# A Transformer layer pair in fp32: value copies in two pieces, and a reordered stage of stick-breaking and softmax attention

## The diff under test

- Third stage: `skip_rows` is loaded first; the copy of 127 partitions into `dv` is issued as one of 112 and one of 15; GpSimd's subtractions run in chunks 2 to 5 instead of 0 to 3.
- Fourth stage, SWA: the two items of a step write one set of banks, so scores of four heads are issued together; bias and maxima are one VectorE instruction each for four heads (two where the key blocks differ); exponentials, transposes, copies and outputs run one step later than before, with four `probs` and `pT` buffers instead of two. The factor AD ** -0.5 moves into the copy of `aq`, in the second stage.
- Fourth stage, stick-breaking: GpSimd's select comes straight after the tanh (its fill is -1.0), and the affine pass behind it. For units 0 to 7 that pass stays on ScalarE, as the last instruction of its step; for units 8 to 15 it is a VectorE `tensor_scalar` ahead of the scan.

```diff
-                sp.dma_start(dv[1:P, :, :], avsv[0:P - 1, :, P:P + SW]).then_inc(dv_in, 16)
+                sp.dma_start(skip_rows[:, :], a["m_skip"].to_broadcast([P, MW])).then_inc(skip_in, 16)
+                for t0, t1 in ((0, 112), (112, P - 1)):
+                    sp.dma_start(dv[t0 + 1:t1 + 1, :, :], avsv[t0:t1, :, P:P + SW]).then_inc(dv_in, 16)
                 sp.dma_start(dv[0:1, 1:TT, :], avsv[P - 1:P, 0:TT - 1, P:P + SW]).then_inc(dv_in, 16)
-                sp.dma_start(skip_rows[:, :], a["m_skip"].to_broadcast([P, MW])).then_inc(skip_in, 16)
...
-                    if c < TT // 2:
-                        if c == 0:
-                            pool.wait_ge(dv_in, 32)
+                    if 2 <= c < 2 + TT // 2:
+                        if c == 2:
+                            pool.wait_ge(dv_in, 48)
                             pool.wait_ge(dv_ready, 1)
-                        two = slice(2 * c, 2 * c + 2)
+                        two = slice(2 * c - 4, 2 * c - 2)
...
                 def own_mask(u):
-                    pool.wait_ge(st_keep, u + 1)
-                    nc.gpsimd.affine_select(own, own, [[0, 2], [-1, P]], ALU.is_gt, 1.0, 0, 1).then_inc(st_mask, 1)
+                    pool.wait_ge(st_tanh, score_chunks(u)[-1][0] + 1)
+                    nc.gpsimd.affine_select(own, own, [[0, 2], [-1, P]], ALU.is_gt, -1.0, 0, 1).then_inc(st_mask, 1)
...
                 for i in range(NP + 3):
                     if i < NP:
                         stick_scores(i)
-                    pair = swa_pair(i)
-                    if pair:
-                        swa_scores(pair[0])
+                    if swa_pair(i):
+                        swa_scores(i)
                     if 2 <= i < NP + 2:
                         stick_transposes(i - 2)
-                    for m in swa_pair(i - 1):
+                    for m in swa_pair(i - 2):
                         swa_transposes(m)
-                    for m in swa_pair(i - 2):
+                    for m in swa_pair(i - 3):
                         swa_outputs(m)
-                    if pair:
-                        swa_scores(pair[1])
                     if i >= 3:
                         stick_outputs(i - 3)
...
                 def keeps(u):
-                    act.wait_ge(st_tanh, g + 1)
+                    act.wait_ge(st_mask, u + 1)
                     x = keep[:, u % 2, :, 0:c + w]
                     nc.scalar.activation(x, x, ACT.Identity, scale=-0.5, bias=half_col).then_inc(st_keep, 1)
...
                     if i < NP:
                         tanhs(i)
+                    if i < 2:
+                        late_squares(TT - 2 + i)
+                    before = swa_pair(i - 1)
+                    if before:
+                        swa_exps(before[0])
                     if 2 <= i:
                         copy_products(i - 2)
-                    if i < NP:
+                    if before:
+                        swa_exps(before[1])
+                    for m in swa_pair(i - 2):
+                        copy_probs(m)
+                    if i < LATE_KEEP:
                         keeps(i)
-                    for m in swa_pair(i - 1):
-                        copy_probs(m)
-                    if i < 2:
-                        late_squares(TT - 2 + i)
-                    for m in swa_pair(i):
-                        swa_exps(m)
...
-                    nc.vector.scalar_tensor_tensor(sc[:, j, :, P * b0:2 * P], scores_of("swa", m)[:, :, P * b0:2 * P], AD ** -0.5,
-                                                   alibi[:, j::PAIRS, P * b0:], ALU.mult, ALU.add).then_inc(swa_bias, 1)
-                    nc.vector.tensor_reduce(nmax[:, m % SLOTS_A, :], sc[:, j, :, P * b0:], AX.X, ALU.max, negate=True).then_inc(swa_nmax, 1)
+                    nc.vector.tensor_tensor(sc[:, i % 2, :, :, lo:2 * P], made[:, :, :, lo:], two_heads(slopes, i)[:, :, :, lo:],
+                                            ALU.add).then_inc(swa_bias, 2)
+                    nc.vector.tensor_reduce(nmax[:, slot:slot + 2, :], sc[:, i % 2, :, :, lo:], AX.X, ALU.max, negate=True).then_inc(swa_nmax, 2)
...
+                def late_keeps(u):
+                    x = keep[:, u % 2, :, 0:P * (u // 2 + 1)]
+                    dve.wait_ge(st_mask, u + 1)
+                    nc.vector.tensor_scalar(x, x, -0.5, 0.5, ALU.mult, ALU.add).then_inc(st_keep_late, 1)
...
                     if i >= 4:
                         stick_result(i - 4)
-                    if swa_pair(i - 3):
-                        swa_results(swa_pair(i - 3))
-                    pair = swa_pair(i)
-                    if pair:
-                        swa_maxima(pair[0])
+                    if swa_pair(i - 4):
+                        swa_results(swa_pair(i - 4))
+                    if swa_pair(i):
+                        swa_maxima(i)
                     if 1 <= i <= NP:
+                        if i - 1 >= LATE_KEEP:
+                            late_keeps(i - 1)
                         product(i - 1, 0)
-                    if pair:
-                        swa_maxima(pair[1])
-                    if 1 <= i <= NP:
                         product(i - 1, 1)
```

More of the change, by code:

```diff
@@ L468, in _ @@
                         nc.scalar.copy(ak[:, 0, rows], ps[:, b, :]).then_inc(ak_ready, 1)
-                        nc.scalar.copy(aq[:, 0, rows], ps[:, b + 1, :]).then_inc(unit_free[v % 4], 1)
+                        nc.scalar.mul(aq[:, 0, rows], ps[:, b + 1, :], AD ** -0.5).then_inc(unit_free[v % 4], 1)
                     elif chunks[c][0][0] == "sz":
@@ L478, in _ @@
                             ins = nc.scalar.mul(dict(aq=aq, sq=sq, sk=sk)[kind][:, j, rows], ps[:, b + g, :],
-                                                SD ** -0.5 if kind == "sk" else 1.0)
+                                                1.0 if kind == "sq" else SD ** -0.5)
                         ins.then_inc(unit_free[v % 4], 1)
@@ L971, in build @@
         prod_T = at("stick_products_T", 1536, 2, 2 * TT, P)
-        pT = at("swa_probs_T", 20992, 2, 4, P)
-        sc = at("swa_scores", 39440, PAIRS, 2, ROW)
-        probs = at("swa_probs", 30208, 2, 2, ROW)
+        pT = [at(f"swa_probs_T{i}", f, 4, P) for i, f in enumerate((20992, 21504, 25088, 25600))]
+        sc = at("swa_scores", 39440, 2, 2, 2, ROW)
+        probs = [at(f"swa_probs{i}", f, 2, ROW) for i, f in enumerate((30208, 30728, 41496, 42016))]
         sq_d = at("late_h_sq", 48048, MD)
@@ L977, in build @@
         nmax, esum, rden = (col[:, 228 + 16 * i:244 + 16 * i].rearrange("p (b e) -> p b e", e=2) for i in range(3))
-        st_z, st_tanh, st_keep, st_mask, st_scan, st_pv, st_out = (
-            sem(f"st_{n}") for n in ("z", "tanh", "keep", "mask", "scan", "pv", "out"))
+        st_z, st_tanh, st_mask, st_keep, st_keep_late, st_scan, st_pv, st_out = (
+            sem(f"st_{n}") for n in ("z", "tanh", "mask", "keep", "keep_late", "scan", "pv", "out"))
+        LATE_KEEP = NM // 2
         swa_qk, swa_bias, swa_nmax, swa_exp, swa_pv, swa_out = (
@@ L1016, in build @@
         for i in range(NP):
-            score_sets += [("stick", g) for g, _, _ in score_chunks(i)] + [("swa", m) for m in swa_pair(i)]
+            score_sets += [("stick", g) for g, _, _ in score_chunks(i)] + ([("swa", i)] if swa_pair(i) else [])
         def scores_of(kind, n):
@@ L1022, in scores_of, with two_heads, alike @@
             return ps[:, first:first + 2, :]
+        def two_heads(x, i):
+            first, second = 2 * i % PAIRS, (2 * i + 1) % PAIRS
+            return x[:, [first, second][0]:(second + 1 if second > first else None):second - first]
+        def alike(i):
+            return key_blocks(2 * i // PAIRS) == key_blocks((2 * i + 1) // PAIRS)
         with nc.Block() as block:
@@ L1075, in scores_read @@
                         before, m = score_sets[t - 2]
-                        pe.wait_ge(st_tanh if before == "stick" else swa_bias, m + 1)
+                        if before == "stick":
+                            pe.wait_ge(st_tanh, m + 1)
+                        else:
+                            pe.wait_ge(swa_bias, 2 * m + 2)
                 def stick_scores(u):
@@ L1085, in stick_scores, with swa_scores @@
                                              start=True, stop=True).then_inc(st_z, 1)
[L1087 to L1095, removed]
+                def swa_scores(i):
+                    scores_read("swa", i)
+                    for m in swa_pair(i):
+                        n, j = m // PAIRS, m % PAIRS
+                        lo = P * (n - 1) if n else 0
+                        for e in range(2):
+                            rows = slice(64 * e, 64 * e + 64)
+                            own = 0 if (2 * j + e) // 3 == e else 1
+                            nc.tensor.matmul(scores_of("swa", i)[:, e, 256 * (m % 2) + P * key_blocks(n)[0]:256 * (m % 2 + 1)],
+                                             aq[rows, j, P * n:P * (n + 1)], ak[rows, own, lo:P * (n + 1)],
```

(74 more changed lines are left out.)

## The program it belongs to

```python
def swa_branch(q, k, v, sinks):        # 6 heads of 64, window 128, ALiBi, one sink per head
    scores = einsum("bnqkgd,bnskd->bnkgqs", qb, kk) * AD ** -0.5
    scores = where(valid, scores + alibi, -inf)
    probs = softmax(concatenate([scores, sink], -1))[..., :-1]
    return einsum("bnkgqs,bnskd->bnqkgd", probs, vv)

def stickbreak_branch(q, k, v):        # 4 heads of 64, blocks of 128 queries
    z = einsum("bhqd,bhsd->bhqs", qb, kh) * SD ** -0.5
    log_keep = where(strict, log_sigmoid(-z), 0.0)          # strict: key before query
    suffix = cumsum(log_keep, reverse=True) - log_keep
    a = where(strict, exp(log_sigmoid(z) + suffix), 0.0)
    return einsum("bhqs,bhsd->bhqd", a, vh)

# the layer: y = [mlstm * silu, swa * silu, stick * silu] @ w_out, then a gated residual
```

## Baseline

| | us |
|---|---|
| median of three timed runs | 1177.31 |
| profiled execution | 1167.9 |
| its span, slowest core (core 1) | 1166.1 |

### Profiler output for the unedited kernel

One profiled execution on the slowest core, in us unless ns is written; L12 is line 12 of the kernel. 1 busy time (PEld: TensorE's weight loads), 2 busy tenths in 40 slices (PEclk: granted clock), 3 DMA queues, 4 the chain that ended last, 5 costly groups with the idle time before them and its releaser, 6 DMA issues.

```text
span 1166.1 us, 16555 instructions; the slowest of 8 cores (1152.8 to 1166.1 us)
## 1 busy us (share of the span) xinstructions
PE 1018.0 (87%) x6755; PEld 872.7 (75%) x6755; DVE 616.9 (53%) x1167; ACT 359.7 (31%) x657; POOL 189.1 (16%) x287
## 2 busy tenths in 40 slices
PE   2799999999998096878769998699999699999897
PEld 2378998789995094666548877398889478999897
DVE  3744222364611065867695562699979942136521
ACT  3343232425422066777432242300000234010001
POOL 1000000000000053830060000028883000000000
PEclk9899999999998587999969999699999788999999
DMA  9644232222320200000280019143037400789930
GB/s 299 225 155 171 73 109 69 95 98 94 107 57 17 54 7 1 1 1 1 73 256 1 1 56 310 72 153 137 1 132 270 154 1 1 261 286 340 343 130 19
DMA packets 24818, 134.97 MB, mean 116 GB/s; under 512 B 4040, under 2 KB 5911, under 8 KB 19495
## 3 DMA queue, kind: packets, MB, share of 16 engines
q1 hardware_dynamic: 24231, 133.37, 33.1%
q10 hardware_dynamic: 288, 0.54, 0.1%
q0 software_dynamic: 224, 0.01, 0.1%
HBM read 131.80 MB, written 0.52 MB: 113 GB/s over the span
## 4 chain that ended last, share of the span: by engine, by line
PE 29%; DVE 14%; DMA 5%; issue 2%; ACT 1%; SPq 0%; DVEq 0%; ACTq 0%
PE ps L1566 8%; PE ps L1753 7%; DVE relu_dots L2251 4%; PE ps L1989 3%; DMA weight_ring<-in_up 3%; PE ps L1892 3%; DMA own_rope_tables<-in_own_rope 2%; DVE conv_T L2322 2%; PE ps L1963 2%; DVE conv_sums L2322 2%; PE ps L1766 1%; PE ps L1924 1%; PE ps L1940 1%; PE ps L1783 1%; DVE y_high L112 1%
## 5 line engine op out<-in xcount | busy, mean ns | idle before, releaser
L553 DVE TENSOR_TENSOR w_in_low<-w_in_ring,w_in_high 128x1024 fp32r<-128x1024 f32 (+2 forms) x52 | 61.0, 1186 | 156.3 <-ACT w_in_high L439 155.9
L360 PE MATMUL ps<-w_in_high,h_split 128*128 128x256 f32 x576 | 125.5, 286 | 0.0
L360 PEld LDWEIGHTS ps<-w_in_high,h_split 128*128 128x128 f32 x576 | 98.0, 194 | 0.1
L365 PE MATMUL ps<-h_split,w_in_high 128*128 128x512 f32 (+2 forms) x336 | 96.2, 394 | 1.6 <-DVE h_split L546 1.6
L1753 PE MATMUL ps<-own_h_T,weight_ring 128*128 128x130 f32 (+1 forms) x704 | 90.1, 292 | 4.2 <-DVE own_h_T L2170 4.2
L1753 PEld LDWEIGHTS ps<-own_h_T,weight_ring 128*128 128x128 f32 x704 | 89.1, 197 | 6.1 <-DVE own_h_T L2170 4.5
L1753 PE MATMUL ps<-h_T,weight_ring 128*128 128x130 f32 x640 | 74.1, 278 | 5.0 <-DMA weight_ring<-in_up 5.0
L1753 PEld LDWEIGHTS ps<-h_T,weight_ring 128*128 128x128 f32 x640 | 73.6, 194 | 5.5 <-issue 5.5
L439 ACT CAST w_in_high<-w_in_ring 128x1024 fp32r<-128x1024 f32 (+2 forms) x52 | 52.8, 1019 | 79.0 <-DMA w_in_ring<-in_w_in 79.0
L365 PEld LDWEIGHTS ps<-h_split,w_in_high 128*128 128x128 f32 (+2 forms) x336 | 61.0, 182 | 18.2 <-issue 2.0
L360 PE MATMUL ps<-w_in_low,h_split 128*128 128x256 f32 x192 | 55.1, 287 | 0.0
(11 more groups left out here) (428 smaller groups left out, 2101.1 us busy)
## 6 DMA issues: line engine op xcount, KB each, us to landing
weight_ring<-in_win SPq DMA_DIRECT2D x12, 2048.0 KB, 8.6
w_in_ring<-in_w_in SPq DMA_DIRECT2D x44, 512.0 KB, 4.1
weight_ring<-in_up SPq DMA_DIRECT2D x11, 2048.0 KB, 12.6
down_side<-in_down SPq DMA_DIRECT2D x10, 704.0 KB, 13.7
w_mod_shift_scale<-in_w_mod SPq DMA_DIRECT2D x3, 2048.0 KB, 22.3
weight_ring<-in_down SPq DMA_DIRECT2D x3, 1408.0 KB, 9.4
w_mod_gate<-in_w_mod SPq DMA_DIRECT2D x4, 1024.0 KB, 7.0
w_out<-in_w_out SPq DMA_DIRECT2D x2, 2048.0 KB, 11.2
```

Of the source, the lines that this page charges most:

```text
L360: mm = nc.tensor.matmul(ps[:, b + i // 2, WIDE * (i % 2):WIDE * (i % 2 + 1)], h[:, k, P * i:P * (i + 1)], w, start=start, stop=stop)
L365: mm = nc.tensor.matmul(ps[0:width, b + g, :], w[:, first:first + width], h[:, k, :], start=start, stop=stop)
L553: nc.vector.tensor_tensor(w_tile(w_parts_in[1], v, k0, k1), w_tile(w_ring, v, k0, k1), w_tile(w_parts_in[0], v, k0, k1).bitcast(F32), ALU. ...
```

## Expected

The third stage was taken as bound by a transfer, the fourth by in-order waits between engines; 30.4 + 3.5 + 9 = 43 us off 1177.3 gave 1134 us, range 1119 to 1148 us.

## Timing with the edit

New time over old: 0.966, so faster.

The kernel after took 0.966 of the time of the kernel before (95% interval 0.9632 to 0.9687): 3.4%, or 40 us of 1177.6. Two of its executions ran with one die at a lower clock (1223.77 and 1237.97 us), which pulls the plain median up to 1180.58 us; the ratio compares the other four, 1135.42 to 1138.91 us, with those of before.

The account below looks back on a forecast made before the run.

Parts of the forecast that it names:

- an idle stretch of TensorE in the third stage: Third stage, before the state matmul: with skip_rows issued first, TensorE's whole 30.4 us of idle goes.
- the clock behind it: Behind the third stage's gap TensorE runs at granted 0.50; without the idle stretch, 3.5 of about 9 us come back.
- The fourth stage's 9 us: Fourth stage, 132 us of in-order waits between TensorE, ScalarE and VectorE, none full: relieving ScalarE and TensorE saves 9 us.
- a later wait: Third stage, chunk 2: GpSimd first asks for dv there; the 112-partition piece should spread, so nothing waits.
- The fallback that the forecast named: Third stage: pieces don't spread, GpSimd waits for dv in chunk 2, keeping some 22 of the 30 us.
- the row of 41.19 us: Third stage: the value copy holds the SyncE queue for 41.19 us, so skip_rows is issued only at 398.36.
- ScalarE would wait for a nearly full GpSimd: Fourth stage, early units: ScalarE waits for GpSimd's select, while GpSimd is nearly full with cell results.
- A misread bound: Fourth stage: ScalarE loses the affine passes of units 8 to 15, about 14.6 of 20.2 us.
- TensorE's wait before the SWA scores: Fourth stage: TensorE's 7.7 us of idle there, nearly all behind the tanh, should go, both items being issued at once.

## Looking back

### Why the prediction was right, and where it wasn't

The forecast was 43 us less than before, in three terms: 30.4 for an idle stretch of TensorE in the third stage, 3.5 for the clock behind it, 9 for the fourth stage. Measured were 40 us less, of which the stages show 34.7 (third) and 3.6 (fourth). The forecast range, 1119 to 1148 us, would have held with no gain in the fourth stage at all, so the hit doesn't confirm that term.

**The main cause** is the value copy into `dv`, the step between neighbouring stick-breaking values. As one transfer of 127 partitions it ran on about one of sixteen DMA engines (1 MB in some 41 us, 23 GB/s at a DMA share of 0.07), and GpSimd, behind it TensorE, waited for `skip_rows`, which was queued behind it. As 112 and 15 partitions it was issued in 1.8 us, and the DMA engines moved 182 GB/s in the 10 us around it. The third stage fell from 87.6 to 52.9 us. The third stage's part of the change alone took the kernel to 0.9721 of before, and all the rest alone to 0.9986, which can't be told from no change. The Trainium skill, page "DMA: Bandwidth & Descriptors", section "Why a DMA increments its semaphore by 16 and not by 1", says that a transfer runs on the largest number of engines up to 16 that divides its slowest dimension, and names 127 partitions as a case of one engine. By that rule 112 gets sixteen; the trace agrees, with a DMA share of 0.07 during the copy before, and of 0.78 after in the 10 us in which both pieces were issued, with skip_rows (192 KB) and the ALiBi table (768 KB).

**The idle stretch and the clock** were right in size: 33.9 us forecast for the stage, 34.7 measured. The idle stretch was 29.6 to 32.2 us on the eight cores and is gone on all. The clock's 3.5 us lie between two cases: on five cores the granted clock was 0.51 to 0.55 over the 10 us behind the gap, and the stage gained about 5 us more than the gap; on the other three it was 0.77 to 0.79, and the stage gained 0.2 us more. In the kernel after it is 1.00 over the same 10 us on every core.

**The reason given for the idle stretch was half wrong.** The forecast said that with skip_rows issued first "the whole 30.4 us goes", and gave the split the part of keeping a later wait away. That later wait is real: with skip_rows first and the copy in one piece the third stage took 77.6 us, since GpSimd waited 26.3 us for the copy itself at its first subtraction, and TensorE 19.5 us. But the new order isn't needed: with the copy in two pieces and skip_rows behind it the stage took 52.6 us, the full gain. The split is the cause; the order without it is worth 10 us. In both runs the subtractions stayed two chunks later, and what that is worth isn't shown. The fallback that the forecast named, about 22 us kept if the pieces didn't spread, is close to the 24.7 us measured with one piece. A smaller slip of reading: the row of 41.19 us is not the large copy, whose issue took 0.85 us, but the next one in the queue, a 7 KB copy of one partition, which stayed at issue while the large one moved.

**The fourth stage's 9 us is the step that failed**: it gave 3.6 us (133.4 to 129.8, medians of eight cores), or 5.7 against the 135.6 us that the old fourth stage took behind the new third one. Three things:
- The select in front of the affine pass (`keep = 0.5 - 0.5 * tanh`). The forecast saw that ScalarE would wait for a nearly full GpSimd, and gave it no price of its own. At unit 3 of the 16 stick-breaking units GpSimd had a root power of 5.45 us and a first cell result of 4.3 us ahead of the select; ScalarE waited 4.6 us and TensorE's granted clock fell to 0.50 for 5 us. With GpSimd's cell results one step later, and the root power where it was, the stage took 125.3 us in the median of the cores: 4.5 us back, and 8.1 of the forecast 9. Two of the eight cores stayed at about 131 us; why isn't known.
- A misread bound. The affine passes of units 12 to 15 moved to VectorE, not of 8 to 15, so ScalarE lost 7.6 us of them (20.2 to 12.6) and not 14.6. It mattered little in either direction: with all of them on ScalarE the stage took 128.9 us.
- Work put off. At the tanh of unit 12 the new kernel was 8.6 us ahead, and 3.6 at the end. The sliding-window attention (SWA) work that runs a step later was probably part of the lead, and came back in the last steps. That is a reading of the timelines and not shown by a run; the runs only exclude VectorE's affine passes for more than 1.2 of the 5.0 us.

TensorE's wait before the SWA scores fell by 4.4 us, as forecast in kind, but its wait before the SWA transposes rose by 3.6 us (6.6 to 10.2), so that little of it was won on that engine.

### What to carry to other kernels

Look at the GB/s and the DMA share of a slow transfer before its place in the queue: a megabyte at 23 GB/s and a DMA share of 0.07 was a shape that didn't spread, and cutting 127 partitions into 112 and 15 cured it, while moving another load ahead of it mostly moved the stall (24.7 of 34.7 us stayed). When a short instruction moves to another engine's in-order queue, price what stands ahead of it there: a select of 0.41 us behind a cell result of 4.3 us cost the stage 4.5 us. And when a pipeline gets one more step of slack, compare the end of the stage, not the middle: of a lead of 8.6 us there 3.6 were left at the end.

### What the runs showed of the hardware

- The one-engine transfer also held back the issue of the next: a 7 KB copy behind it stayed 41.19 us in SyncE's queue, and everything behind it as well. On the eight cores it was 41.05 to 41.24 us; behind the two pieces the same copy took 1.54 to 2.48 us to issue.
- A GpSimd select that started during a VectorE scan ended just behind it. In the kernel after, those of the last four units took 1.45 to 1.91 us instead of 0.41, ending about 0.2 us behind a scan's end:

```profile
494.83 3.40 DVE L1314 TENSOR_TENSOR_SCAN stick_products<-stick_keep,masks 128x768 f32<-128x768 f32 x2
...
496.51 1.91 POOL L1047 TENSOR_SCALAR_AFFINE_SELECT stick_keep<-stick_keep 128x256 f32<-128x256 f32 x1 [9.07 <-ACT stick_keep L1183]
```

  The scans end at 498.23 us, the select at 498.42. Selects of the same core that met no scan took 0.41 us, those beside VectorE's bias additions, which read one operand from PSUM, among them. The Trainium skill, page "SBUF — State Buffer", section "Who interferes with whom", says that a VectorE instruction with two SBUF inputs contends with a GpSimd instruction that reads SBUF. The trace agrees, since the scan reads two SBUF operands; no run here takes the overlap away.
- GpSimd's power of 128 partitions by 32 elements took 5.45 us, as long as thirteen selects of 256 elements; the multiplication of the same shape behind it took 0.25 us, so nothing in its shape tells of that.
